# Moving the rounded weights of three lead stages, one fill stage and one projection within a 512-byte line

## The chip, the cores and the metric

One core of one Trainium2 chip runs the whole program. The metric is the device time in microseconds. Three timed runs of the kernel before gave 1051.54, 1052.73 and 1053.18 us, with a median of 1052.73 us.

## What is computed

The reference is a float32 transformer over 256 tokens of width 1024, in three layers. Layer 0 has a mixer of windowed attention and a block-wise gated recurrence (HGRN2), layer 1 a chunked attention with a relative bias, layer 2 three attentions (MoBA, a forgetting attention, an attention to a second sequence) merged by gates. Each layer ends in a feed-forward network. The frame that matters here, from the reference:

```python
for layer in range(DEPTH):                       # two layers, then second_block for the third
    y = rms_norm(h, nw[0])
    y = even_mixer(...) if layer % 2 == 0 else odd_mixer(...)   # both end in  o @ w_out
    h = h + rms_norm(y, nw[1])
    y = conv_ffn(rms_norm(h, nw[2]), w_up, conv_w, conv_b, w_down)
    h = h + rms_norm(y, nw[3])
# third layer
    x = x + merged @ w_out
    h2 = rms_norm_2(x, g_ffn)
    x = x + (silu(h2 @ w_gate) * (h2 @ w_up)) @ w_down
```

So three times a product with an output matrix is followed by a norm over each token, and that norm by the product with the feed-forward's first matrix. Every product is kept near float32 accuracy: each operand is split in two parts that TensorE's fp32r type holds, `hi` (the rounded value) and `lo` (the rest), and three of the four partial products are added up.

## The kernel before

**The weight stream.** All weights pass as 347 units of at most 128 x 1024 words, in a fixed order (`STREAM`). Here are the stages by the numbers of their units: `even_a` 0 to 7, `even_f` 8, `even_q` 12, `even_i` 16 to 19 (the values of the recurrence), `fill` 20 to 31 (the gate inputs of the recurrence and the keys and values of the second sequence), `even_out` 32 to 39, `lead0` 40 to 45, `up0` 46 to 83, `down0` 84 to 105, `odd_v` 106, `odd_qk` 114, `odd_out` 130 to 137, `lead1` 138 to 143, `up1` 144, `down1` 182, the third layer's projections from 204, `merge_out` 273 to 280, `lead2` 281 to 286, `up2` 287, `down2` 325 to 346.

Each unit goes through four engines. SP loads it (line 560) into `raw`. ScalarE rounds it into `hi` (line 655). VectorE writes the rest, raw minus `hi`, into `lo` (line 1569). TensorE multiplies. ScalarE and VectorE take the units strictly in the order of the stream, each engine's other work lying between them at points that the program writes out (`units(upto)` takes all units below `upto`).

**The ring.** `raw` and `lo` are one piece of memory, of 10,384 words in each partition, `hi` another of 10,480 words. Units follow each other through both and begin again at the front; each ring has room for RAW = 10 units of 1024 words and a little more (`LO_RING`, `HI_RING`, line 81; up to unit 39 for two units less). `ring()` (line 84) gives every unit a beginning in each ring. The beginning is the first place behind the unit before whose remainder by 128 words (a line of 512 bytes) is `16 * (7 - a)` in `hi` and `16 * (0 - b)` in `lo`, where `DIST` (line 78) holds `(a, b)` of the stage, and (0, 0) where it has none. So (0, 0) gives 112 and 0, (7, 1) gives 0 and 112, and (1, 0) gives 96 and 0. As `hi` itself begins 16 words further along a line than `lo`, and the activations at the same place of a line as `lo`, the places seen from the activations are: with (0, 0) both begin where they do; with (7, 1) `hi` begins 16 words later in the line and `lo` 16 earlier; with (1, 0) `hi` begins 16 words earlier and `lo` where they do.

`ring()` also notes, as `GIVER[n]`, the youngest unit whose words unit n will overwrite. SP waits until TensorE has finished with that one before it loads unit n:

```python
if GIVER[n] >= 0:
    sp.wait_ge(unit_used, GIVER[n] + 1)                                   # line 548
sp.dma_start(raw_at(n)[:, :WIDTH[n]], dram["weights"][n][:, :WIDTH[n]])   # line 560
```

SP takes its loads in order, so a load that waits holds up those behind it. Before the change `GIVER[n]` is n - 10 for the third lead unit of each layer: 32 for unit 42, 130 for unit 140, 273 for unit 283.

**The end of a mixer, where the lead units come in.** The output products (`even_out`, `odd_out`, `merge_out`) do the two tiles of 128 tokens one after the other for their last seven units (`TAIL` = 7): first tile 0 of all of them, and `tile_done` is raised; then tile 1 of the same seven, and each unit is raised as used when its tile 1 is done. So the eighth unit from the end (32, 130, 273) is used before `tile_done`, and the next one (33, 131, 274) only after it, as the first of the tile-1 pass. While TensorE does tile 1, ScalarE, VectorE and GpSimd make the norm of tile 0, and before its seventh unit of eight TensorE turns that norm into features (`turn_normed`, matmuls of line 1121). In the two first layers VectorE's part begins like this (ScalarE's and the third layer's have the same first line, 691, 995 and 2070):

```python
units(last(name) + RAW - TAIL)                                             # line 1638
weigh_product(g, 0, base, tile_done, TAILS.index(name) + 1)                # line 1639
```

RAW - TAIL is 3. So both engines first take the first three lead units, and only behind these the norm of tile 0: `weigh_product` (line 1593) or, in the third layer, `add_residual` (line 1663), the means and roots, and the scaling of line 1607, for whose two halves `turn_normed` waits.

**How the units are multiplied.** In `lead`, `fill` and the output stages the activations (128 x 128) are loaded as weights and the unit's words are the moving operand, 256 columns a matmul in `lead` (line 1381) and `fill` (line 1252), 512 in `even_i` (line 1237) and the output stages. In `up`, `gates`, `odd_qk` (lines 1109, 1110, 1101) the unit's words are loaded as weights and the activations move. Matmuls of 256 columns whose unit changes its place: 144 in each lead stage, 288 in `fill`; `even_i` has 48 of 512 columns.

Of the kernel before, what the change touches and what calls it, by code (L numbers as in the profile page):

```python
# [66 lines left out]
def last(name):  # L67

    return FIRST[name] + COUNT[name]
# [5 lines left out]


LEAD, TAIL, LEADS = 6, 7, 3
DIST = {"even_f": (7, 1), "even_q": (7, 1), "even_out": (7, 1), "lead0": (7, 1), "up0": (1, 0), "up1": (1, 0), "up2": (1, 0), "odd_qk": (7, 1), "odd_out": (7, 1), "lead1": (7, 1),
        "gates": (7, 1), "branches": (7, 1), "merge_out": (7, 1), "lead2": (7, 1)}
STEP, LINE = 16, 128  # L80
LO_RING, HI_RING = RAW * UNIT + LINE + STEP, RAW * UNIT + LINE + 7 * STEP

# [1 line left out]
def ring():  # L84
# [5 lines left out]
    for n in range(UNITS):  # L90
        both, last_owner = [], -1
        for i, size in enumerate((HI_RING, LO_RING)):
            if n < last("fill") + FEW:
                size -= kept
            elif n == last("fill") + FEW:
                owner[i][size - kept:] = [last("fill") - 1] * kept
            rest = STEP * ((7, 0)[i] - DIST.get(names[n], (0, 0))[i]) % LINE
            p = end[i] + (rest - end[i]) % LINE
# [2006 lines left out]
```

## Time and profile before

| | |
|---|---|
| timed runs | 1051.54, 1052.73, 1053.18 us |
| profiled execution | 1051.1 us |
| its span | 1049.3 us |
| TensorE matmuls busy | 1039.6 us, 99% of the span |
| weight loads into TensorE | 913.0 us, 87% |
| VectorE | 739.7 us, 70% |
| ScalarE | 634.3 us, 60% |
| GpSimd | 116.7 us, 11% |
| read from HBM | 190.67 MB, 183 GB/s over the span |

The span runs from the first to the last instruction, 1.8 us less than the execution's time. Lengths of matmuls are modelled: they overlap, and one of 276 ns lets the next start after some 113 ns; what counts in them is by how much two forms differ. An L with a number is a line of the kernel.

### The profile page before, as it was taken

The numbers are of one execution on the slowest core, as the hardware profiler recorded it, in microseconds if no ns is written. First come the engines' busy times: TensorE is split into PE (matmuls) and PEld (weight loads), VectorE is DVE, ScalarE is ACT, GpSimd is POOL, SyncE is SP. The second block draws the span as 40 slices with busy tenths as digits, with TensorE's granted clock in tenths as the row PEclk, the third lists the DMA queues.
The fourth block names the chain that finished last, engine by engine and source line by source line (L and its number), as shares of the span: only waits on it lengthen the run. The fifth ranks groups of instructions, "written<-read, shape, count | busy, mean of one in ns | idle before, by whom it ended". The sixth has DMA issues, their size and how long they took to land.

```text
span 1049.3 us, 16501 instructions
## 1 busy us (share of the span) xinstructions
PE 1039.6 (99%) x6536; PEld 913.0 (87%) x6536; DVE 739.7 (70%) x1114; ACT 634.3 (60%) x1089; POOL 116.7 (11%) x143
## 2 busy tenths in 40 slices
PE   8999999999999999999999999999999999999998
PEld 6988889888888898898888888889889989888887
DVE  6887776998846567769888556957656885666751
ACT  5767656776644567557767444447876655655630
POOL 4021000131100000001111000221110000111100
PEclk9999999999999999999999999999999999999999
DMA  7752548665663854466656656465544555665661
GB/s 266 273 200 79 181 142 280 188 196 177 203 199 122 300 172 151 124 238 200 189 176 218 188 184 210 153 208 164 172 133 122 181 159 199 199 189 175 214 187 41
DMA packets 57116, 192.80 MB, mean 184 GB/s; under 512 B 6856, under 2 KB 9808, under 8 KB 57040
## 3 DMA queue, kind: packets, MB, share of 16 engines
q1 hardware_dynamic: 57040, 191.76, 56.5%
q8 instruction: 52, 0.85, 0.3%
q14 instruction: 24, 0.20, 0.1%
HBM read 190.67 MB, written 1.06 MB: 183 GB/s over the span
## 4 chain that ended last, share of the span: by engine, by line
PE 89%; DVE 5%; ACT 2%; DMA 1%; POOL 1%; issue 1%; SPq 0%; DVEq 0%; ACTq 0%; POOLq 0%
PE ps L1020 28%; PE ps L1109 20%; PE ps L1101 13%; PE ps L1110 10%; PE ps L1381 5%; PE ps L1252 3%; DVE lo L1569 2%; PE ps L1439 2%; PE ps L1168 2%; PE ps L1178 2%; PE ps L1189 2%; DMA raw<-in_weights 1%; PE ps L1121 1%; PE ps L1291 1%; POOL hr L591 1%
## 5 line engine op out<-in xcount | busy, mean ns | idle before, releaser
L1569 DVE TENSOR_TENSOR lo<-raw,hi 128x1024 fp32r<-128x1024 f32 (+2 forms) x347 | 431.9, 1266 | 86.8 <-ACT hi L655 84.0
L655 ACT ACTIVATE hi<-raw 128x1024 fp32r<-128x1024 f32 (+2 forms) x347 | 347.8, 1036 | 92.0 <-DMA raw<-in_weights 85.7
L1109 PE MATMUL ps<-y_both,hi 128*128 128x512 f32 x912 | 310.7, 389 | 0.0
L1110 PE MATMUL ps<-y_both,lo 128*128 128x256 f32 x912 | 251.8, 276 | 0.0
L1109 PEld LDWEIGHTS ps<-y_both,hi 128*128 128x128 f32 x912 | 171.2, 188 | 35.7
L1110 PEld LDWEIGHTS ps<-y_both,lo 128*128 128x128 f32 x912 | 171.2, 188 | 0.0
L1101 PE MATMUL ps<-y_both,hi 128*128 128x256 f32 x784 | 137.3, 279 | 0.8 <-DVE lo L1569 0.8
L1101 PEld LDWEIGHTS ps<-y_both,hi 128*128 128x128 f32 x784 | 118.4, 188 | 3.8 <-issue 2.6
L1101 PE MATMUL ps<-y_both,lo 128*128 128x256 f32 x392 | 108.4, 277 | 0.0
L1020 PE MATMUL ps<-hi,y_both 128*128 128x512 f32 x352 | 94.2, 382 | 2.2 <-DVE lo L1569 1.4
L1020 PE MATMUL ps<-hi,h_hi 128*128 128x512 f32 x294 | 91.0, 391 | 0.0
L1020 PE MATMUL ps<-lo,h_hi 128*128 128x512 f32 x294 | 90.7, 390 | 0.0
L1020 PE MATMUL ps<-hi,h_lo 128*128 128x512 f32 x294 | 90.7, 389 | 0.0
L600 POOL TENSOR_TENSOR h_lo<-pt,h_hi 128x256 fp32r<-128x256 f32 x66 | 51.7, 784 | 312.6 <-ACT h_hi L737 312.6
L1020 PEld LDWEIGHTS ps<-hi,y_both 128*128 128x128 f32 x352 | 63.6, 188 | 15.8 <-DVE lo L1569 2.2
L751 ACT ACTIVATE pr<-ps 128x512 f32<-128x512 f32 x57 | 33.9, 594 | 66.9 <-PE ps L1110 66.9
L1101 PEld LDWEIGHTS ps<-y_both,lo 128*128 128x128 f32 x392 | 73.6, 188 | 0.0
L1737 DVE TENSOR_TENSOR pr<-ps,pr 128x512 f32<-128x512 f32 x57 | 39.2, 688 | 47.5 <-ACT pr L751 47.3
L1020 PEld LDWEIGHTS ps<-hi,h_lo 128*128 128x128 f32 x294 | 55.2, 188 | 11.7
L1020 PEld LDWEIGHTS ps<-lo,h_hi 128*128 128x128 f32 x294 | 55.2, 188 | 11.6
L1020 PEld LDWEIGHTS ps<-hi,h_hi 128*128 128x128 f32 x294 | 54.7, 188 | 11.1
L1020 PE MATMUL ps<-lo,y_both 128*128 128x512 f32 (+1 forms) x176 | 53.9, 380 | 0.0
(292 smaller groups left out, 1392.1 us busy)
## 6 DMA issues: line engine op xcount, KB each, us to landing
raw<-in_weights SPq DMA_DIRECT2D x331, 512.0 KB, 4.0
gain<-in_gains SPq DMA_DIRECT2D x10, 512.0 KB, 7.4
raw<-in_weights SPq DMA_DIRECT2D x8, 384.0 KB, 7.7
bias<-in_rel SPq DMA_DIRECT2D x16, 128.0 KB, 2.1
raw<-in_weights SPq DMA_DIRECT2D x8, 256.0 KB, 2.6
mem_x<-in_mem SPq DMA_DIRECT2D x2, 512.0 KB, 10.0
h<-in_x SPq DMA_DIRECT2D x2, 256.0 KB, 2.7
h<-in_x SPq DMA_DIRECT2D x1, 512.0 KB, 6.5
```

The source lines that it names most:

```text
L600: pool.tensor_tensor(h_lo[:, j, :], pt[:, j % 2, :S], h_hi[:, j, :].bitcast(F32), ALU.subtract).then_inc(h_lo_done, 1)
L655: act.activation(hi_at(n)[:, :w], raw_at(n)[:, :w], ACT.Copy).then_inc(hi_done, 1)
L751: act.activation(pr[:, j % 2, :].rearrange("p (a b) -> p a b", a=2), both_parts(j, 1), ACT.Copy).then_inc(low_part, 1)
L1020: mm = pe.matmul(ps[:, base + 2 * t + half_, :cw], x[:, k, tok], w(n)[:, c0:c0 + cw], start=i == 0 and k == 0, stop=i == 2 and n == last(n ...
L1101: mm = pe.matmul(dst, w(n)[:, at], x(k), start=first and k == 0, stop=final and k == nk - 1)
L1109: pe.matmul(dst, hi_at(n)[:, at], y_both[:, :, k, :], start=k == 0, stop=False)
L1110: mm = pe.matmul(dst[:, 0:S], lo_at(n)[:, at], y_hi[:, k, :], start=False, stop=k == KD - 1)
L1168: mm = pe.matmul(dst, q[:, t * P:(t + 1) * P], k[:, :n], start=True, stop=True)
L1252: mm = pe.matmul(ps[:, 6, t * 256:t * 256 + 256], x[:, k, t * P:(t + 1) * P], w(n)[:, c], start=k == 0 and x is yh and w is hi_at, stop=k ...
L1381: mm = pe.matmul(lead_place(layer, j, t), x[:, k, tok], w(n)[:, c], start=k == 0 and i == 0, stop=k == KD - 1 and i == 2)
L1569: dve.tensor_tensor(lo_at(n)[:, :w], raw_at(n)[:, :w], hi_at(n)[:, :w].bitcast(F32), ALU.subtract).then_inc(lo_done, 1)
L1737: dve.tensor_tensor(p, both_parts(j, 0), p, ALU.add).then_inc(summed, 1)
```

## The change

`DIST` gets (1, 0) for `even_i` and `fill`, which had no entry, that is (0, 0), and for `lead0`, `lead1` and `lead2`, which had (7, 1). (1, 0) is what `up0`, `up1` and `up2` have. Nothing else is edited; `AT` and `GIVER` follow from `ring()`.

```diff
-DIST = {"even_f": (7, 1), "even_q": (7, 1), "even_out": (7, 1), "lead0": (7, 1), "up0": (1, 0), "up1": (1, 0), "up2": (1, 0), "odd_qk": (7, 1), "odd_out": (7, 1), "lead1": (7, 1),
-        "gates": (7, 1), "branches": (7, 1), "merge_out": (7, 1), "lead2": (7, 1)}
+DIST = {"even_f": (7, 1), "even_q": (7, 1), "even_i": (1, 0), "fill": (1, 0), "even_out": (7, 1), "lead0": (1, 0), "up0": (1, 0), "up1": (1, 0), "up2": (1, 0), "odd_qk": (7, 1), "odd_out": (7, 1), "lead1": (1, 0),
+        "gates": (7, 1), "branches": (7, 1), "merge_out": (7, 1), "lead2": (1, 0)}
```

## Rows read from the trace of the kernel before

**Rows 1.** The page: busy time by engine, granted clock in 40 slices, shares of the chain.
```profile
PE 1039.6 (99%) x6536; PEld 913.0 (87%) x6536; DVE 739.7 (70%) x1114; ACT 634.3 (60%) x1089; POOL 116.7 (11%) x143
...
PEclk9999999999999999999999999999999999999999
...
PE 89%; DVE 5%; ACT 2%; DMA 1%; POOL 1%; issue 1%; SPq 0%; DVEq 0%; ACTq 0%; POOLq 0%
```

**Rows 2.** Chain that ended last, 120 to 170 us: start, length, engine, line.
```profile
125.66 5.75 PE ps L1291 x24
131.42 3.75 DMA raw<-in_weights
135.19 1.07 ACT hi L655
...
136.29 0.69 DVE lo L1569
...
137.43 0.69 DVE xhat L1593
...
143.42 0.50 DVE xhat L1607
...
143.96 1.09 PE ps L1121 x8
```

**Rows 3.** Loads of line 560 issued from 131 to 139 us, and their landing.
```profile
L560 SPq DMA_DIRECT2D raw<-in_weights x2: 327/328/328, 131.4 to 138.3; - x2
...
DMA to landing us min/median/max: 3.7/3.7/3.7
```

**Rows 4.** VectorE in order of time, 432 to 440 us: start, length, instruction, idle before.
```profile
432.05 1.23 DVE L1569 TENSOR_TENSOR lo<-raw,hi 128x1024 fp32r<-128x1024 f32 x1 [1.77 <-ACT hi L655]
433.19 1.28 DVE L1593 TENSOR_TENSOR xhat<-ps,gain 128x512 f32<-128x512 f32 x2
...
439.17 0.88 DVE L1607 TENSOR_SCALAR xhat<-xhat,rstd 128x512 f32<-128x512 f32 x2 [0.67 <-POOL rstd L585]
```

**Rows 5.** Loads of line 560 issued from 427 to 435 us, and their landing.
```profile
L560 SPq DMA_DIRECT2D raw<-in_weights x2: 328/328/328, 427.4 to 434.3; - x2
...
DMA to landing us min/median/max: 3.5/3.5/3.5
```

**Rows 6.** TensorE in order of time, 432 to 440 us.
```profile
439.19 0.62 PE L1439 MATMUL ps<-hi,y_lo 128*128 128x512 f32 x2
439.71 0.55 PE L1121 MATMUL ps<-ident,xhat 128*128 128x128 f32 x3
```

**Rows 7.** VectorE in order of time, 836 to 878 us.
```profile
853.43 1.28 DVE L1663 TENSOR_TENSOR h<-ps,h 128x512 f32<-128x512 f32 x2
...
856.83 0.88 DVE L1607 TENSOR_SCALAR xhat<-xhat,rstd 128x512 f32<-128x512 f32 x2 [0.67 <-POOL rstd L585]
859.39 1.23 DVE L1569 TENSOR_TENSOR lo<-raw,hi 128x1024 fp32r<-128x1024 f32 x1 [1.68 <-ACT hi L655]
```

**Rows 8.** Loads of line 560 issued from 843 to 854.6 us.
```profile
L560 SPq DMA_DIRECT2D raw<-in_weights x2: 327/328/328, 843.5 to 854.5; - x2
```

**Rows 9.** ScalarE in order of time, 857.9 to 859.5 us.
```profile
858.29 1.06 ACT L655 ACTIVATE hi<-raw 128x1024 fp32r<-128x1024 f32 x1 [2.75 <-DMA raw<-in_weights]
```

**Rows 10.** TensorE in order of time, 852.9 to 860.5 us.
```profile
859.38 0.63 PE L1020 MATMUL ps<-hi,h_lo 128*128 128x512 f32 x2
859.85 0.82 PE L1121 MATMUL ps<-ident,xhat 128*128 128x128 f32 x6
```

**Rows 11.** Matmuls that read hi or lo: count, min/median/max ns, first and last start.
```profile
L1101 PE MATMUL ps<-y_both,hi x784: 276/276/388, 29.9 to 803.3; 128*128 128x256 f32 x196
L1381 PE MATMUL ps<-hi,y_both x288: 279/280/366, 147.7 to 881.2; 128*128 128x256 f32 x144
L1381 PE MATMUL ps<-lo,y_both x144: 276/280/281, 148.1 to 880.7; 128*128 128x256 f32 x144
L1252 PE MATMUL ps<-hi,y_both x64: 278/283/387, 69.6 to 87.5; 128*128 128x256 f32 x64
L1252 PE MATMUL ps<-lo,y_both x32: 280/283/283, 69.8 to 87.3; 128*128 128x256 f32 x32
L1252 PE MATMUL ps<-hi,lo x64: 281/281/384, 90.9 to 122.2; 128*128 128x256 f32 x64
```

**Rows 12.** Warm-up matmuls of line 1208, busy time and starts (x) in three stretches.
```profile
1.20:3.20 2.00, 2.00 (x5) 1.64 (x6) 1.00 0.69 208
3.20:5.20 2.00, 2.00 (x7) 1.55 (x6) 1.00 0.91 254
7.60:8.60 1.00, 1.00 (x5) 0.90 (x6) 1.00 0.93 335
```

## Prediction

> **What bounds the kernel now.** I read the page first. TensorE is busy 99% of the span, holds 89% of the chain that ended last, and its granted clock is full in every slice [rows 1]. So nearly every microsecond that TensorE has to wait is a microsecond of the run, and a shorter matmul is a gain. Then I read the chain by stretches, to see where it leaves TensorE. Between mixer and feed-forward of the first layer it does: at 131.42 us it goes to a weight load, from there to ScalarE's rounding, VectorE's split, the norm of tile 0, and back to TensorE's turning of that norm at 143.96 [rows 2]. That load is unit 42, the third lead unit: it was issued as soon as unit 32 was used, and both engines take it ahead of the norm. A load of 3.7 us is thus on the path that sets the end already, in a place where nothing was left between it and TensorE.
>
> The change has two effects that must be priced apart: words lie elsewhere in the line, which may alter a matmul's length, and the ring is cut otherwise, which alters what a load waits for.
>
> **The ring.** I worked through the ring's arithmetic of its code. Before, the output stage and the lead stage share the remainders 0 and 112, so the lead units follow without a gap: unit 39 ends at 8192 in `hi`, 40 lies at 8192, 41 at 9216, and 42 wraps to 0, exactly over unit 32. After, the lead stage wants 96 and 0: 40 goes to 8288, 41 to 9312, 42 wraps to 96 and covers 96 to 1120, the rest of unit 32 and the first 96 words of unit 33 (1024 to 2048). Its giver becomes 33. The same in the second layer: 137 ends at 6144, 138 lies at 6240, 139 at 7264, 140 at 8288 to 9312, where unit 131 begins at 9216; giver 131 for 130. And in the third: 281 at 9312, 282 wraps to 96, 283 at 1120 to 2144, where unit 274 begins at 2048; giver 274 for 273. In all, 14 lead units wait for a unit later than before and 15 up units for one earlier, because the gap of 96 words that used to lie ahead of `up` now lies ahead of `lead`. `even_i` and `fill` begin 16 words earlier in `hi` and keep their givers.
>
> Units 33, 131 and 274 are the first of the tile-1 pass: used only after `tile_done`. So a load that used to come before the norm now starts after the norm's data are ready, and ScalarE and VectorE, which take it ahead of the norm, hold the norm back. What stands behind it: on SP the following loads (each was to wait for a later unit anyway, 1.4 us apart); on ScalarE the squares of the norm; on VectorE the weighing, the means, the scaling; on GpSimd the roots; and on TensorE the turning.
>
> First layer. Unit 33's use comes when the load after unit 42's was issued before: 138.3 for 131.4, 6.9 us later, landing 3.7 us after the issue as before [rows 3]. So landed 142.0, rounded by 143.1 (1.07 us), split starts 143.1 for 136.29: 6.8 us later [rows 2]. From the split's start to TensorE's turning the chain of before has no slack, so all of it arrives: 6.8 us.
>
> Second layer. 434.3 for 427.4, landing after 3.5 us [rows 5]: landed 437.8, rounded by 438.9, split at 438.9 for 432.05 [rows 4], 6.9 us later. The scaling moves from 439.17 to 446.0; TensorE was ready for it at 439.65 (two matmuls 0.23 us apart behind 439.19) and started at 439.71 [rows 6]. Price 6.9 us.
>
> Third layer. The load is the one now issued at 854.5 [rows 8]; it lands for ScalarE at 858.29 [rows 9], and VectorE's split can start at 859.39 [rows 7]. Its next instruction starts 1.14 us behind a split's start (432.05 to 433.19 in rows 4), so the residual starts at 860.5 for 853.43, 7.1 us late; the scaling moves from 856.83 to 863.9, and the first half of it takes 0.5 us. TensorE turned at 859.85 without a wait [rows 10], so here 2.5 us were slack: it starts at 864.5. Price 4.6 us.
>
> Sum of the waits: 6.8 + 6.9 + 4.6 = 18.3 us. Everything behind shifts with it (tile 1's norm waits for TensorE's last output unit), so I expect no part given back: in `up`, TensorE waits for nothing. The other 11 later lead units stand behind the norm on both engines, which now comes 5 to 7 us later itself, while their givers come 1.4 us later: nothing. The 15 up units that are free earlier: nothing, as only TensorE is on the chain there.
>
> **The clock after a wait.** All idle time of TensorE before adds up to 9.7 us (1049.3 less 1039.6, rows 1), so no row shows what single pauses of 5 to 7 us in mid-run do. The nearest are the start's: the warm-up matmuls came 12 in 4.0 us, and later 5 in 1.0 us [rows 12], half the pace after an engine that had done nothing: 1.2 for 2.4 GHz. (The clock column says 1.00 there, but the starts tell.) If each wait ends like that start, some 4 us go at half pace: 2 us lost each. Bounds: 0 (the clock stays), and 4 us each (twice that stretch). I take 2 us for the two long waits and 1 for the short one, as the less sure: 5 us.
>
> The Trainium skill has a rule here that speaks against the change. Its page "TensorE: Matmul & The Clock Gate", section "Why this matters for your kernels", says that pauses between bursts of matmuls in mid-kernel put the engine back to its half rate. By that rule all three waits would cost a return, 6 us for my 5; no run here shows it yet, and the sum stands without it.
>
> **The places.** A 256-column matmul takes 276 ns in its best form; in `lead` 280 with `hi` 16 words later and `lo` 16 earlier; in `fill` 283 where neither is moved, 281 on the second sequence's units [rows 11]. After the change `lead` has `hi` where its `lo` was (280) and `lo` where `fill`'s was (283). That is 0 for 288 matmuls and +3 ns for 144: +0.4 us. In `fill`, `hi` goes from 283 or 281 to 280 for 64 and 128 matmuls, -0.3 us; `lo` stays. `even_i`'s 48 of 512 columns: no row has these places; I take 0, and with the same 7 ns either way 0.3 us. Sum 0. Bounds: all of them at 276 gains 432 x 4 + 96 x 7 + 192 x 5 = 3.4 us; all at 283 loses 432 x 3 + 192 x 2 = 1.7 us. VectorE's and ScalarE's own passes over a unit may change a little too; they hold 5% and 2% of the chain [rows 1] and work ahead of TensorE in these stages, so I take nothing for them.
>
> **The sum.** 1051.1 + 18.3 + 5 + 0 = 1074.4 us, from the profiled execution. It stands 1.6 us under the median of the runs; I split that and say 1075.
>
> **The rivals.**
>
> (a) The waits come, the clock stays: 1051.1 + 18.3 = 1069.4. For it: the profile before never leaves the full clock. Against: no wait there was this long, and the start's pace.
>
> (b) The other side: the waits don't come, and the places help. This needs the third lead unit to be off the norm's path (a load that lands before `tile_done`), and all the matmuls to reach 276: 1051.1 - 3.4 = 1047.7. It is one gain with one condition: as the smallest wait, 4.6 us, is larger than all of the gain, it decides only if none of the three waits is there. Against it speaks the chain, which runs through this very load in the first layer [rows 2]; for it, that in the other two layers the chain stays on TensorE there.
>
> (c) The change does nothing that can be measured: no waits for the same reason, and places that cancel, 1051 to 1053.
>
> (d) Worse: each return of the clock takes twice as long, and the half-paced TensorE makes later units late: 1051.1 + 18.3 + 12 + 1.7 = 1083.
>
> **How the numbers follow.** The forecast, waits and clock, 0.70; (a) 0.16; (b) 0.04; (c) 0.03; (d) 0.07. The range runs from the waits with the best places and no loss of clock (1051.1 + 18.3 - 3.4 = 1066) to (d), 1083, and leaves out (b), (c) and a part of (d). A difference of 0.2%, 2 us, is about what can be told from none here. Slower 0.93, same 0.03, faster 0.04.
>
> **What would show it.** Right: in each layer ScalarE idles 6 to 9 us ahead of the third lead unit's rounding, put down to the weight load; the turning (line 1121) waits 6 to 7 us in the first two layers and about 4.6 in the third, put down to line 1607; the matmuls behind it run some 4 us at half pace; the `lead` and `fill` stages themselves last as long as before within 0.5 us. Wrong: if TensorE does not wait ahead of line 1121, the ring's part fails, and with it everything; if it waits and the matmuls behind keep their pace, (a); if `lead`'s matmuls change by more than 4 ns, the places are mis-sized.

## The result, and the profile after

The changed kernel takes 1075.93 us (median of 4 runs, 1074.51 to 1076.12) against 1052.55 for the one before: a ratio of 1.0219 [1.0203, 1.0235], 2.2% slower. The prediction was 1075.

The page of the changed kernel, with the lines that answer to [rows 1]:

```profile
span 1072.7 us, 16501 instructions
...
PE 1045.0 (97%) x6536; PEld 917.0 (85%) x6536; DVE 740.5 (69%) x1114; ACT 634.0 (59%) x1089; POOL 117.1 (11%) x143
...
PEclk9999989999999999999999999999999999999999
...
PE 87%; DVE 5%; ACT 2%; DMA 2%; POOL 1%; issue 1%; SPq 0%; DVEq 0%; ACTq 0%; POOLq 0%
```

The same 6536 matmuls are there. TensorE's idle time went from 9.7 us (1049.3 less 1039.6) to 27.7, 18.0 more; its busy time rose by 5.4. That is the whole of the 23.4 us by which the span grew: 18.0 of waiting, 5.4 of the same work done more slowly.

Where the waiting is stands in the chain that ended last, 120 to 170 us (start, length, engine, line). [Rows 2] is the same place before:

```profile
126.34 12.65 PE ps L1291 x54
...
139.01 3.42 DMA raw<-in_weights
...
142.45 1.07 ACT hi L655
...
143.54 0.03 DVE lo L1569
...
144.69 0.69 DVE xhat L1593
...
150.67 0.50 DVE xhat L1607
...
151.21 1.97 PE ps L1121 x8
153.18 3.59 PE ps L1291 x12
156.77 7.05 PE ps L1381 x60
...
164.69 9.88 PE ps L1381 x84
```

The last lines in the same chain before:

```profile
145.06 2.77 PE ps L1291 x12
147.82 7.06 PE ps L1381 x60
...
155.76 9.89 PE ps L1381 x84
```

The chain has the same members as before. Only the load is issued later, 139.01 for 131.42 us, after TensorE's output products have run 12.65 us on instead of 5.75, and the turning (line 1121) is 7.25 us late, 151.21 for 143.96. The third lead unit's rounding now waits in all three layers; ScalarE in order of time, three stretches, in the brackets the idle time before and what ended it:

```profile
142.45 1.06 ACT L655 ACTIVATE hi<-raw 128x1024 fp32r<-128x1024 f32 x1 [8.45 <-DMA raw<-in_weights]
...
447.00 1.06 ACT L655 ACTIVATE hi<-raw 128x1024 fp32r<-128x1024 f32 x1 [5.83 <-DMA raw<-in_weights]
...
875.36 1.06 ACT L655 ACTIVATE hi<-raw 128x1024 fp32r<-128x1024 f32 x1 [7.96 <-DMA raw<-in_weights]
```

And TensorE in order of time, at the turning of tile 0's norm in the three layers:

```profile
151.21 1.97 PE L1121 MATMUL ps<-ident,xhat 128*128 128x128 f32 x8 [6.71 <-DVE xhat L1607]
...
455.81 1.97 PE L1121 MATMUL ps<-ident,xhat 128*128 128x128 f32 x8 [6.88 <-DVE xhat L1607]
...
881.54 1.70 PE L1121 MATMUL ps<-ident,xhat 128*128 128x128 f32 x8 [4.13 <-DVE xhat L1607]
```

Three pauses, 17.7 us together. In the first layer the same eight matmuls take 1.97 us for 1.09 before [rows 2], and the 12 output matmuls behind them 3.59 for 2.77, together 1.7 us more. That is the clock. Its windows (us; TensorE busy and matmuls, weight loads, VectorE, ScalarE, GpSimd; granted clock; DMA share, GB/s):

```profile
144.50:151.20 6.70, 0.00 (x0) 0.00 (x0) 5.04 (x11) 3.02 (x7) 1.11 (x2) 0.76 0.59 206
151.20:154.80 3.60, 3.59 (x13) 3.20 (x14) 2.88 (x5) 2.14 (x3) 0.00 (x0) 0.50 0.00 0
154.80:158.40 3.60, 3.60 (x25) 3.25 (x24) 2.69 (x4) 1.50 (x5) 0.00 (x0) 1.00 0.55 143
...
455.80:458.60 2.80, 2.79 (x11) 2.60 (x12) 2.33 (x4) 1.38 (x3) 0.00 (x0) 0.50 0.00 0
...
877.40:881.50 4.10, 0.01 (x1) 0.00 (x0) 3.40 (x8) 2.28 (x5) 0.56 (x1) 1.00 0.82 303
881.50:885.30 3.80, 3.76 (x14) 3.27 (x15) 3.35 (x5) 2.62 (x4) 0.00 (x0) 0.55 0.05 17
885.30:889.00 3.70, 3.70 (x27) 3.40 (x26) 2.70 (x5) 1.64 (x5) 0.00 (x0) 1.00 0.61 166
```

Behind each pause 2.8 to 3.8 us run at a granted clock of 0.50 to 0.55, that is 1.2 for 2.4 GHz for all or nearly all of them. (The counts of matmuls in these windows can't be compared, as they mix forms of 128, 256 and 512 columns.)

The starts of the three turnings cut the run into four parts, so that the difference can be told by stage [rows 2, 6, 10]:

| part of the span | before | after | more | of it pause, clock |
|---|---|---|---|---|
| start to the first turning | 143.96 | 151.21 | 7.25 | 6.7, none |
| first to second | 295.75 | 304.60 | 8.85 | 6.9, about 1.8 |
| second to third | 420.14 | 425.73 | 5.59 | 4.1, about 1.4 |
| third to the end | 189.45 | 191.16 | 1.71 | none, about 1.7 |

The clock's shares are worked out from windows behind the turning that opens the part, length times what the clock lacks of 1: 3.60 x 0.50, 2.80 x 0.50, 3.80 x 0.45. What neither column explains is some 0.5 us ahead of the first pause, most of it there by line 1101's first matmul, at 30.3 us for 29.9 [rows 11], before any moved unit. This is a difference between runs and not the places of `even_i` and `fill`: less its wait, TensorE comes to the first turning at 143.82 to 144.66 us in the four kernels here that leave these two stages alone, and at 143.23 to 144.65 in the five that move them (144.50 in this one).

### The profile page after: what moved, and what is told of

Same layout as the page of the kernel before. It is cut to its first block, busy times and chain, and to the rows that moved or that the text cites. A ratio compares the mean times of both kernels' runs of the same rounds, so it can differ in the third digit from the quotient of the medians.

```text
span 1072.7 us, 16501 instructions
## 1 busy us (share of the span) xinstructions
PE 1045.0 (97%) x6536; PEld 917.0 (85%) x6536; DVE 740.5 (69%) x1114; ACT 634.0 (59%) x1089; POOL 117.1 (11%) x143
## 4 chain that ended last, share of the span: by engine, by line
PE 87%; DVE 5%; ACT 2%; DMA 2%; POOL 1%; issue 1%; SPq 0%; DVEq 0%; ACTq 0%; POOLq 0%
PE ps L1020 27%; PE ps L1109 19%; PE ps L1101 13%; PE ps L1110 10%; PE ps L1381 5%; PE ps L1252 3%; DVE lo L1569 2%; PE ps L1168 2%; DMA raw<-in_weights 2%; PE ps L1439 2%; PE ps L1291 2%; PE ps L1178 2%; PE ps L1189 1%; PE ps L1121 1%; POOL hr L591 1%
## 5 line engine op out<-in xcount | busy, mean ns | idle before, releaser
L1020 PEld LDWEIGHTS ps<-hi,h_hi 128*128 128x128 f32 x294 | 55.0, 189 | 11.2
```

What stands on the lines that cost most here:

```text
L1020: mm = pe.matmul(ps[:, base + 2 * t + half_, :cw], x[:, k, tok], w(n)[:, c0:c0 + cw], start=i == 0 and k == 0, stop=i == 2 and n == last(n ...
```

## The experiments

The theory: the shifted ring makes the third lead unit wait for a unit that is used after `tile_done`, that holds up the norm, and each pause also costs a stretch at half clock; where the words lie in the line costs nothing. The rival: some of the 2.2% comes from the places themselves. Ratios are to the kernel before, run again beside them on the same chip: its median was 1052.19 us beside the kernels with the waits alone, with `even_i` and `fill` alone, with the pauses filled and with the third unit behind the norm, and 1051.97 beside the other three.

**The waits alone, no word moved.** The places of before; only the three loads wait for one unit more.

```diff
 AT, GIVER = ring()
+for _name, _giver in (("lead0", "even_out"), ("lead1", "odd_out"), ("lead2", "merge_out")):
+    GIVER[FIRST[_name] + 2] = FIRST[_giver] + 1
```

> All places in the line are those of before; only the third lead unit of each layer (42, 140, 283) waits for one unit more (33, 131, 274), as after the change. Theory (late load: the wait holds the norm of tile 0 back, TensorE pauses ahead of line 1121, and its clock falls): the whole loss is here, 1052.5 + 23.4 = 1076 us, within 1.5, with pauses of 6.7, 6.9 and 4.1 us. Rival (places: the matmuls of the moved units are slower, or the split and rounding passes): 1052.5 us, within 1, and no pause.

Measured: 1075.19 us, ratio 1.0219 [1.0204, 1.0234], the same as the change. TensorE at the three turnings (two more lines in the program, so 1123 is 1121):

```profile
150.82 1.97 PE L1123 MATMUL ps<-ident,xhat 128*128 128x128 f32 x8 [6.94 <-DVE xhat L1609]
...
456.36 1.97 PE L1123 MATMUL ps<-ident,xhat 128*128 128x128 f32 x8 [6.89 <-DVE xhat L1609]
...
882.59 1.09 PE L1123 MATMUL ps<-ident,xhat 128*128 128x128 f32 x8 [4.03 <-DVE xhat L1609]
```

Three waits of one unit, with all data where it was, make all of the loss; the other 11 lead units, which wait as before here, have no part in it.

**The places alone, in `even_i` and `fill`.** The change without its entries for the lead stages.

```diff
-... "lead0": (1, 0), ... "lead1": (1, 0), ... "lead2": (1, 0)}
+... "lead0": (7, 1), ... "lead1": (7, 1), ... "lead2": (7, 1)}
```

> The change without its three lead entries: even_i and fill have the new places, all waits are those of before. Late load: no pause, 1052.5 us within 1 (fill some 0.3 us shorter, even_i some 0.2 us longer). Places: 336 of the 768 moved matmuls are here, so some 10 of 23 us, 1062 us.

Measured: 1052.18 us, ratio 1.0001 [0.9992, 1.0010]. At line 1121 TensorE waits 0.32 us in the first layer and not at all in the other two, and its busy time is that of before within 0.5 us:

```profile
PE 1040.1 (99%) x6536; PEld 914.0 (87%) x6536; DVE 740.7 (71%) x1114; ACT 634.1 (60%) x1089; POOL 117.0 (11%) x143
```

This half of the change is worth nothing that can be measured, within 1 us either way.

**All places of the change, without the waits.** The output stages get (1, 0) as well. The gap then opens ahead of the output stage, and the lead units lie over units 32, 130 and 273 again.

```diff
-... "even_out": (7, 1), ... "odd_out": (7, 1), ... "merge_out": (7, 1), ...
+... "even_out": (1, 0), ... "odd_out": (1, 0), ... "merge_out": (1, 0), ...
```

> The changed kernel with the three output stages at the new places too, so the ring's gap of 96 words moves from ahead of the lead units to ahead of odd_out and merge_out (and away in the first layer). Lead, fill and even_i lie as in the changed kernel, the third lead units wait for 32, 130 and 273 again. Late load: no pause ahead of line 1121, 1052.2 us, up to 1 us more for the output stages' 288 matmuls of 512 columns at the new places. If the new places of lead cost anything, or if a gap anywhere costs a pause: above 1056 us.

Measured: 1052.38 us, ratio 1.0003 [0.9993, 1.0012]. The three turnings, without a pause:

```profile
144.31 1.09 PE L1121 MATMUL ps<-ident,xhat 128*128 128x128 f32 x8
...
440.42 1.09 PE L1121 MATMUL ps<-ident,xhat 128*128 128x128 f32 x8
...
860.68 1.03 PE L1121 MATMUL ps<-ident,xhat 128*128 128x128 f32 x8
```

The lead units have the places that the change gives them, and the loss is gone. So the places of `lead` cost nothing that can be measured; those of the output stages moved with them, and only the two together are shown to be neutral. By the ring's arithmetic 16 other units (seven of `odd_out`, eight of `merge_out`, the first of `lead1`) wait for a unit later here than before, and that costs nothing either: what counts is which unit a load comes to wait for, not that it is a later one.

**The pauses filled.** In the changed kernel, TensorE gets 14, 14 and 8 matmuls that nobody reads ahead of the three turnings, into a bank that is free there. In the trace each of them is two, so 28, 28 and 16.

```diff
-            def warm_up(n):
+            def warm_up(n, b=7):
...
                 if u == 6:
+                    warm_up(14, 3)
                     turn_normed(3, 4, 0)
...
                 if k == 6:
+                    warm_up(14, 3)
                     turn_normed(6, 4, 0)
...
-                      turn_next=lambda: turn_normed(8, 4, 0))
+                      turn_next=lambda: (warm_up(8, 3), turn_normed(8, 4, 0)))
```

> The changed kernel with matmuls that nobody reads put ahead of the turning of tile 0 (14, 14 and 8 of 128 x 256 in float32, about 0.43 us each, 6.0, 6.0 and 3.4 us, shorter than the pauses of 6.7, 6.9 and 4.1). If the half-rate clock behind each pause is a cost of its own: TensorE does not go idle for long, the clock stays at 2.4 GHz, the stretch behind the pause is 1.5 to 2 us shorter in each layer, 1076 - 5 = 1071 us. If that stretch is slack: 1076 us.

Measured: 1069.94 us, ratio 1.0169 [1.0154, 1.0185], with the clock at 1.00 over the whole span. TensorE at the three turnings, in the first with the added matmuls:

```profile
144.06 6.21 PE L1208 MATMUL ps<-ones 128*128 128x256 f32 x28
151.23 1.09 PE L1121 MATMUL ps<-ident,xhat 128*128 128x128 f32 x8 [0.96 <-DVE xhat L1609]
...
454.08 1.09 PE L1121 MATMUL ps<-ident,xhat 128*128 128x128 f32 x8 [0.86 <-DVE xhat L1609]
...
878.65 1.09 PE L1121 MATMUL ps<-ident,xhat 128*128 128x128 f32 x8 [0.78 <-DVE xhat L1609]
```

The first turning starts when it did, 151.23 for 151.21: the wait for the norm is there, only filled. The turning takes 1.09 us again, and the parts behind the three turnings are 1.75, 1.16 and 1.61 us shorter than in the changed kernel, 4.5 together. By the medians the clock's price is 6.0 us (1075.93 less 1069.94), by the ratios 5.3. What is left over the kernel before, 17.8 us, is the waiting.

**The third lead unit behind the norm.** In the changed kernel, ScalarE and VectorE take only two lead units ahead of the norm (four lines, two on each engine; the helpers serve `down0` and `down1` too).

```diff
-                units(last(name) + RAW - TAIL)
+                units(last(name) + RAW - TAIL - 1)
...
-            units(last("merge_out") + RAW - TAIL)
+            units(last("merge_out") + RAW - TAIL - 1)
```

> The changed kernel, places and waits as they are, but ScalarE and VectorE take only two lead units ahead of the norm of tile 0, the third behind it. Late load: the load is as late as in the changed kernel and nobody waits for it; the pauses of 6.7, 6.9 and 4.1 us go, and with one more split ahead of tile 1's norm up to 1 us a layer is paid instead: 1053 to 1056 us. Places: 1076 us, as the places are unchanged.

Measured: 1055.07 us, ratio 1.0030 [1.0019, 1.0042]. Here the load still waits for unit 33, but the norm doesn't wait for the load. The turnings of tiles 0 and 1 in the first layer, and the one behind `down0`:

```profile
143.23 1.03 PE L1121 MATMUL ps<-ident,xhat 128*128 128x128 f32 x8
...
155.29 1.06 PE L1121 MATMUL ps<-ident,xhat 128*128 128x128 f32 x8 [1.22 <-DVE xhat L1607]
...
340.35 1.06 PE L1121 MATMUL ps<-ident,xhat 128*128 128x128 f32 x8 [0.81 <-DVE xhat L1607]
```

Of the 23 us, 21 come back (1075.93 less 1055.07; 20 by the ratios). So the late load hurts almost only through the order in which the two engines take it and the norm. The 2.9 us that remain fit the waits of the new order: 3.4 us in four, all at the turning of tile 1's norm, 1.22 and 0.53 us in the first two layers and 0.81 and 0.82 behind `down0` and `down1`. There one more split now stands ahead of that norm; behind `down0` VectorE splits two units in a row between the two tiles (2.35 us), where before it split one (1.22).

**One unit more.** As the first experiment, with the loads waiting for 34, 132 and 275.

```diff
+    GIVER[FIRST[_name] + 2] = FIRST[_giver] + 2
```

> As the run that kept the places and let the third lead unit wait for 33, 131 and 274, but for 34, 132 and 275: one unit of the tile-1 pass more, 1.4 us each. Late load: each pause 1.4 us longer, the clock's part as it was or a little more: 1075.2 + 4.1 = 1079.3 us, within 1.5. If the loss were a matter of whether the load comes late and not of how late: 1075 us.

Measured: 1080.21 us, ratio 1.0267 [1.0252, 1.0283]. TensorE at the turnings:

```profile
152.06 1.97 PE L1123 MATMUL ps<-ident,xhat 128*128 128x128 f32 x8 [8.24 <-DVE xhat L1609]
...
887.29 1.97 PE L1123 MATMUL ps<-ident,xhat 128*128 128x128 f32 x8 [5.70 <-DVE xhat L1609]
```

The pauses grow by 1.3, 1.5 (8.43 for 6.89 in the second layer) and 1.7 us, which is about the 1.4 us that one unit of the tile-1 pass takes. The time grows by 5.0, or 5.2 over the medians of the kernel before. Behind `tile_done` the price goes up by the unit; the large step is from the last unit ahead of it to the first behind.

**The third layer alone.** The kernel before with only `lead2` at (1, 0).

```diff
-        ... "merge_out": (7, 1), "lead2": (7, 1)}
+        ... "merge_out": (7, 1), "lead2": (1, 0)}
```

> The kernel before with the new place for the third layer's lead units alone. Late load: one pause of some 4.1 us ahead of line 1121 and one return of the clock of 1.5 to 2 us, 1052.2 + 5.8 = 1058 us, the two other layers as before. If the three layers' waits are not independent of each other: away from 1058 by more than 1.5 us.

Measured: 1058.80 us, ratio 1.0061 [1.0043, 1.0080]. The first layer's turning, and the third's:

```profile
145.10 1.09 PE L1121 MATMUL ps<-ident,xhat 128*128 128x128 f32 x8 [0.44 <-DVE xhat L1607]
...
865.40 1.20 PE L1121 MATMUL ps<-ident,xhat 128*128 128x128 f32 x8 [4.16 <-DVE xhat L1607]
```

One entry of `DIST` sets one pause: 4.16 us in the third layer, 0.44 in the first and none in the second. The loss, 6.4 us [4.5, 8.4] by the ratio, is this pause and some 2 us. The half-paced stretch behind it explains at least 1.5 of these (3.8 us at 0.61 in its windows).

## Why the prediction was right

**The ring.** The step held: third lead unit, later giver, norm held up, at each of the three places and nowhere else: 17.7 of the 18.0 us that TensorE idles more are these three pauses, so the other 11 later lead units and the 15 earlier up units were worth nothing, as the working had it. ScalarE's waits ahead of the rounding, 8.45, 5.83 and 7.96 us, are the 6 to 9 that were named, the second one just short of it. The experiment with the waits alone shows it without the places, the one with all places shows the places without the waits, and the one with the third unit behind the norm shows that the wait works through the engines' order.

**First layer, 6.8 us.** The pause is 6.71, and the turning is 7.25 us later than before; about 0.5 of that is the start of the program. The details partly cancel: unit 33's use and so the load came 7.6 us later (0.5 of it the start again), for 6.9 in the working, but the load landed in 3.42 us after its issue, for 3.75 [rows 2].

**Second layer, 6.9 us.** The pause is 6.88, and the load landed in 3.54 us (443.44 to 446.98 in the chain), for the 3.5 of the working.

**Third layer, 4.6 us.** The pause is 4.13, 4.16 and 4.03 in three kernels: half a microsecond too much. The working took the load's landing over from the load that stood there before; 3.8 us (854.5 to 858.29); the real one landed in 3.42, as the chain has it:

```profile
871.92 3.42 DMA raw<-in_weights
```

What matters more is that the slack was counted: the engines were 7.1 us late by the working, and 2.5 of this cost nothing.

**The clock, 5 us.** Busy time grew by 5.4, and filling the pauses gave back 4.5 to 6.0; with the waits alone busy time grew by 7.2 (1046.8 on its page, for 1039.6). The kind of cost was right: behind each pause TensorE ran at half pace, as at the start behind an engine that had done nothing [rows 12].

The Trainium skill, "TensorE: Matmul & The Clock Gate", section "Why this matters for your kernels", says that pauses between bursts of matmuls put TensorE back to half rate. The trace agrees: a granted clock of 0.50 to 0.55 over 2.8 to 3.8 us behind each pause.

That the sum came out so close is in part luck. The rows of the start were misread: 12 starts in 4.0 us are 3.0 a us, 0.6 of the later 5.0 and not half; only the first 2.0 us, with 5 starts, are at half. By these rows a return costs 4.0 - 12 / 5 = 1.6 us, for the 2 of the working. By the windows the three came to 1.8, 1.4 and 1.7 us, for 2, 2 and 1: the two long waits were priced too high, the short one too low, and the misses cancel.

**The places, 0.** `lead` and `fill`, in the view that groups matmuls by tile (min/median/max ns), answer to [rows 11]:

```profile
L1381 PE MATMUL ps<-hi,y_both x288: 276/281/367, 156.6 to 904.5; 128*128 128x256 f32 x144
...
L1381 PE MATMUL ps<-lo,y_both x144: 274/282/285, 157.1 to 904.1; 128*128 128x256 f32 x144
...
L1252 PE MATMUL ps<-hi,y_both x64: 277/281/388, 70.3 to 88.0; 128*128 128x256 f32 x64
L1252 PE MATMUL ps<-lo,y_both x32: 277/282/284, 70.5 to 87.9; 128*128 128x256 f32 x32
L1252 PE MATMUL ps<-hi,lo x64: 279/284/390, 91.5 to 122.9; 128*128 128x256 f32 x64
```

These forms moved by 1 to 3 ns, some up, some down. In the chain, the halves of a lead stage take 7.05 and 9.88 us in the first layer, for 7.06 and 9.89 before. The seven pieces of `fill` take 3.03, 3.03, 3.06, 3.06, 5.74, 5.93 and 5.74 us, for 3.07, 3.06, 3.02, 3.02, 5.66, 6.05 and 5.66 before: up to 0.12 us either way, and 29.59 for 29.54 in all. So the sum of 0 held by cancelling, and not in every form's own value: on the second sequence's units of `fill`, `hi` was to go from 281 to 280 ns and went to 284 in the one group shown.

`even_i`, for which the working had no row, moved most, by 8 ns, a little over the 7 that it allowed for. Its `hi` matmuls before, and after:

```profile
L1237 PE MATMUL ps<-hi,y_both x32: 388/389/500, 54.6 to 65.8; 128*128 128x512 f32 x32
...
L1237 PE MATMUL ps<-hi,y_both x32: 387/397/497, 55.2 to 66.5; 128*128 128x512 f32 x32
```

The 16 of `lo` went from 389 to 397 as well. If these lengths added up, the 48 would take 0.4 us more; from the first start to the last the stage takes 11.3 us for 11.2, and 11.1 and 11.2 in the two kernels above that have these places without the waits.

**The rivals.** (a), the waits without the clock, 1069.4: it is what the experiment with filled pauses built, 1069.9; it falls for the change itself. (b) and (c) needed the waits to stay away: they fall, and where the waits are taken away (1052.38) the places give no gain. (d), twice the loss of clock, falls too; its second half, later units made late by the slower TensorE, has no row.

## What to carry to other kernels

Where buffers are cut from a ring, a placement rule is also a rule on what waits for what. Before shifting a stage by some words, list for each unit the youngest unit that it now overwrites, and look whether one crosses a point at which another engine's work is released. One unit further can be free, or cost as much as a whole pass: read what the engines that take the load do next, in their written order. And count a pause of TensorE with the half-paced stretch behind it, here 5 to 7 us on 18.

## What was not expected of the hardware

In the third layer the granted clock was still 1.00 in the 4.1 us of the pause, and fell only once TensorE worked again: with the waits alone the eight turning matmuls took 1.09 us, at full pace, and the half-paced stretch came behind them (0.66 over the 3.8 us from the turning's start). In the first two layers the clock fell within the pause (0.76 over its length in the first, 0.71 in the second), and the turning itself was slow. With one unit more, where the third pause is 5.70 us long, the clock fell within that pause too (0.72 over its length), and its turning took 1.97 us. So after a pause the half pace can also meet work that comes some time behind it.

The half-paced stretch behind pauses of nearly one length was not the same each time: 3.6 us in the first layer of the changed kernel, 5.9 with the waits alone (0.50 in both windows here):

```profile
150.80:153.80 3.00, 2.98 (x11) 2.76 (x12) 2.53 (x4) 1.57 (x3) 0.00 (x0) 0.50 0.00 0
153.80:156.70 2.90, 2.90 (x8) 2.25 (x7) 1.58 (x2) 0.57 (x1) 0.00 (x0) 0.50 0.23 23
```

What sets its length in a given run, no run here tells.
